# Weighting the identity by Gelu and gate on VectorE, one row late, in a two-block transformer kernel

**Profiler page.** One profiled execution on the slowest core, in us unless ns is written; L12 is line 12 of the kernel. 1 busy time (PEld: TensorE's weight loads), 2 busy tenths in 40 slices (PEclk: granted clock), 3 DMA queues, 4 the chain that ended last, 5 costly groups with the idle time before them and its releaser, 6 DMA issues.

```text
span 1423.4 us, 22109 instructions
## 1 busy us (share of the span) xinstructions
PE 1292.6 (91%) x8556; PEld 906.2 (64%) x8556; DVE 831.7 (58%) x1896; ACT 609.8 (43%) x1432; POOL 538.2 (38%) x374
## 2 busy tenths in 40 slices
PE   7999999999999999999998999999877787787786
PEld 6888897788999999997896544444222232222232
DVE  3865200355457873477446776667776666677754
ACT  3210221256566665553453544444443444444433
POOL 1100000004878888750042443443444434433331
PEclk9999999999999999999999999999999999999999
DMA  6332321334555556542368999999999999999995
GB/s 239 119 120 92 103 78 59 103 104 148 178 162 186 187 180 196 173 134 90 135 232 343 383 422 420 421 420 422 420 422 421 421 412 422 422 421 422 419 411 242
DMA packets 67653, 381.05 MB, mean 268 GB/s; under 512 B 7521, under 2 KB 7649, under 8 KB 34529
## 3 DMA queue, kind: packets, MB, share of 16 engines
q0 software_dynamic: 36864, 268.45, 45.7%
q1 hardware_dynamic: 29808, 107.49, 23.0%
q10 hardware_dynamic: 880, 3.76, 0.7%
HBM read 378.63 MB, written 1.05 MB: 267 GB/s over the span
## 4 chain that ended last, share of the span: by engine, by line
PE 61%; DMA 26%; ACT 7%; DVE 3%; issue 2%; POOL 1%; DVEq 0%; POOLq 0%; ACTq 0%
PE bank L420 25%; DMA arena_block<-in_experts,arena_block 25%; PE bank L1005 11%; PE bank L454 4%; PE bank L965 3%; PE bank L472 3%; PE bank L418 2%; PE bank L436 1%; PE bank L835 1%; PE bank L505 1%; ACT arena_block L1475 1%; ACT L1463 1%; ACT L1469 1%; ACT arena_block L1473 1%; PE bank L531 1%
## 5 line engine op out<-in xcount | busy, mean ns | idle before, releaser
L1005 PE MATMUL bank<-arena_block 128*128 128x512 f32 x1024 | 495.7, 619 | 101.4 <-ACT arena_block L1475 101.1
L1005 PEld LDWEIGHTS bank<-arena_block 128*128 128x128 f32 x1024 | 183.6, 193 | 401.6 <-ACT arena_block L1475 244.3
L2164 DVE SCALAR_TENSOR_TENSOR ring<-arena_block 128x1024 f32<-128x1024 f32 x256 | 313.2, 1225 | 197.7 <-DMA arena_block<-in_experts,arena_block 161.5
L2220 POOL TENSOR_TENSOR w_lo<-ring,w_hi 128x1024 fp32r<-128x1024 f32 x108 | 262.2, 2447 | 432.3 <-ACT w_hi L1064 432.0
L2236 POOL DMA_INDIRECT arena_block<-in_experts,arena_block x256 | 265.1, 1036 | 392.5 <-PE bank L1005 359.3
L1469 ACT ACTIVATE arena_block<-arena_block 128x1 f32<-128x1 f32 x256 | 51.8, 202 | 324.9 <-DVE ring L2164 323.4
L1064 ACT ACTIVATE w_hi<-ring 128x1024 fp32r<-128x1024 f32 x108 | 113.6, 1054 | 59.1 <-PE bank L454 28.8
L420 PE MATMUL bank<-h_norm,ring 128*128 128x256 f32 x480 | 112.9, 390 | 0.0
L420 PE MATMUL bank<-arena_mix,ring 128*128 128x256 f32 x480 | 109.6, 384 | 1.9 <-DMA const<-in_const 1.9
L420 PE MATMUL bank<-x_hi,w_hi 128*128 128x256 f32 x384 | 109.2, 284 | 1.6 <-POOL w_lo L2220 1.5
L420 PE MATMUL bank<-x_lo,w_hi 128*128 128x256 f32 x384 | 108.7, 283 | 0.0
(11 more groups left out here) (491 smaller groups left out, 2019.3 us busy)
## 6 DMA issues: line engine op xcount, KB each, us to landing
ring<-in_pages SPq DMA_DIRECT2D x189, 512.0 KB, 3.6
late<-in_pages SPq DMA_DIRECT2D x11, 512.0 KB, 6.1
arena_block<-in_experts,arena_block POOLq DMA_INDIRECT x256, 15.2
x_res<-in_xT SPq DMA_DIRECT2D x2, 512.0 KB, 5.0
arena_mix<-in_memT ACTq DMA_DIRECT2D x1, 1024.0 KB, 10.2
arena_block<-in_subkT ACTq DMA_DIRECT2D x1, 1024.0 KB, 4.9
out_tok<-arena_block SPq DMA_DIRECT2D x4, 256.0 KB, 4.9
const<-in_const ACTq DMA_DIRECT2D x1, 974.5 KB, 7.6
```

The lines of the kernel that those rows point to most:

```text
L1005: last = mm(bank[2 * tt + j][:, :], diag[:, slot, :], uv[slot][:, D + j * 512:D + (j + 1) * 512], start=False, stop=stop)
L2164: stt(junk[r % 2], uv[s][:, 0:D], 1.0, htok[:, tt, :], ALU.mult, ALU.mult, accum_out=e_act[:, s:s + 1])\
L2220: nc.gpsimd.tensor_tensor(w_lo[:, slot, :], ring[:, slot, :], w_hi[:, slot, :].bitcast(F32), ALU.subtract)\
```

**Old kernel.**

| what | value |
|---|---|
| time, median of 3 runs | 1425.15 us (1423.94 to 1429.97) |
| the profiled execution's own time | 1425.18 us |
| its span in the trace | 1423.4 us |
| mean granted TensorE clock, share of full speed | 0.988 |
| GpSimd gathers | 256, 268.45 MB, from 760.2 us to 1398.5 us |
| median time from issue to landing of a gather | 15.2 us |

**Computes.**

```python
sc, p = lax.top_k(cand, PEER_TOPK)
eidx = jnp.take_along_axis(cidx, p, axis=-1)
gates = jax.nn.softmax(sc, axis=-1)
ue = u[eidx]
ve = v[eidx]
act = jax.nn.gelu(jnp.einsum('td,thkd->thk', xb, ue).astype(jnp.float32), approximate=False)
return jnp.einsum('thk,thkd->td', (gates * act).astype(x.dtype), ve)
```

**Change tried.** The second and third operation of ScalarE's `gelu` go, with their waits. VectorE gets one operation for each row, `weighted(n)`: it waits for `gelu_ready`, and multiplies the identity by two columns, Gelu and gate, straight into `diag`. In VectorE's program `weighted(n - 1)` stands behind the dot of row n and ahead of the ranking part of that row; the last one stands alone behind all rows.

```diff
         def gelu(n):
 
-            s, tt, m = n % UVS, n // P, n % P
+            s = n % UVS
             act.wait_ge(S("dot_ready"), n + 1)
             A_(e_gelu[:, s:s + 1], e_act[:, s:s + 1], ACT.Gelu).then_inc(S("gelu_ready"), 1)
-            if m % TOPK == 0:
-                act.wait_ge(S("gates_ready"), n // TOPK + 1)
-            act.wait_ge(S("gelu_ready"), n + 1)
-            A_(e_act[:, s:s + 1], e_gelu[:, s:s + 1], ACT.Copy, scale=gate_p[:, tt, m:m + 1]).then_inc(S("weight_ready"), 1)
-            act.wait_ge(S("weight_ready"), n + 1)
-            A_(diag[:, s, :], ident, ACT.Copy, scale=e_act[:, s:s + 1]).then_inc(S("diag_ready"), 1)
...
+        def weighted(n):
+
+            s, tt, m = n % UVS, n // P, n % P
+            dve.wait_ge(S("gelu_ready"), n + 1)
+            ts(diag[:, s, :], ident, e_gelu[:, s:s + 1], gate_p[:, tt, m:m + 1], ALU.mult, ALU.mult).then_inc(S("diag_ready"), 1)
+
         def experts(j):
...
                     .then_inc(S("dot_ready"), 1)
+                if n:
+                    weighted(n - 1)
                 if j == 0 and r < PARTS // 2:
...
+        weighted(2 * P - 1)
         y_mean(1)
         y_out(1)
```

**Forecast.** The prediction took the DMA, at 2.49 us a row, to bound the rows. It added 2.0 (start) + 0 (middle) + 1.1 (end) = +3.1 us to 1425.18, giving 1428.3 us, range 1424.0 to 1437.

**Outcome.** About level: a run takes 0.48% more time than it did.

The changed kernel takes 1432.66 us in the median of 5 runs (1432.11 to 1434.61), against 1425.15 for the kernel before. The ratio is 1.0048, with a 95% interval of 1.0037 to 1.0059, that is +6.8 us (5.3 to 8.4); the two medians alone lie 7.5 apart. The profiled execution took 1432.73 us over a span of 1430.9. The forecast was 1428.3, +3.1.

A forecast was written before the change was run, and what follows sets the result against it.

The forecast's parts named there:

- The sum: Whole kernel: 2.0 us at the first rows, 0 in the middle, 1.1 behind the last dot, +3.1 us in all.
- The bounds of the known terms alone: Whole kernel: lowest and highest total of the counted losses, 0 + 0.9 and 3.1 + 1.3, giving 1426.1 to 1429.6 us.
- the first rival: Blocks with queries and the change of halves: gathered rows land too late, up to 1.8 us each, 1440.9 us; chance 11%.
- What goes: ScalarE loses two operations a row, 178 us of busy time; not the bound, so counted as nothing.
- What comes: One VectorE operation a row, 0.34 us (0.29 to 0.40), about 0.26 of its time, fitting in 0.65 us of waiting.
- What moves: Each row's diagonal waits for the next row's dot: matmuls and gathers 1.8 us later, hidden by the queue of gathers.
- The start: First rows, short gather queue: the delay is not hidden, TensorE 3.1 us late at row 4; 2.0 us taken as lost.
- The end: Behind the last dot: the last two rows' matmuls follow it, so the end comes 1.1 us later (0.9 to 1.3).
- VectorE as the bound by waiting out gather issues (2): All rows: the new operation costs over 0.65 us a row beside gather issues; 1440 to 1560 us; chance 5%.
- The loop's latency (3): About 240 rows: 1.8 us more over 8 slots sets the pace, 0.23 us a row, +54, 1482 us; chance 3%.
- Faster (4): Some ten rows of the start: shorter path where rows landed early, 0.8 us less a row, 1417 us; chance 3%.
- nothing at the start (5): First rows: no measurable loss, only 1.1 us behind the last dot, 1426.3 us; 78% together with the main case.

**Why the prediction was right or wrong.**

The sign and the range held (1424.0 to 1437.0). The sum, +3.1, was under half of the measured +6.8, in the main for a term that it lacked: 2.0 to 2.9 us of the difference of 3.7. What is left (0.8 to 1.7) isn't located. The bounds of the known terms alone, 1426.1 to 1429.6, miss the measured 1432.7. It lies in the range because that had been widened for the milder half of the first rival, which did not come: that is luck.

- *What goes* (178 us of ScalarE, counted at nothing): right. It lost 178 us and no run shows a gain from it.
- *What comes* (0.34 us, hidden in 0.65 us a row): price right, 0.345. VectorE's waits for landings shrank from 149.4 to 98.6 us (820 to 1400 us) and the DMA stayed the bound. But an operation is also an instruction, and in the sum's "2.0 + 0 + 1.1" the middle was put at nothing: the profile lists the fetches of VectorE's instructions among the packets of the DMA engines that set the pace, and from row 55 on nearly each of them comes with a step of the landings. This is the step that failed. Its size is 2.0 to 2.9 us of 575.75 in the profiles, 1.7 by the runs with the operation alone, and with one idle instruction a row 2.1 by the runs but 1.1 to 2.0 by the profile's middle. The same number of instructions without any operation gave the same step rows.
- *What moves* (lag of 1.8 us, hidden between start and end): right. Landing 13.5 us as forecast, at least 10.0 (forecast 9.7 behind the queries); the lag alone left the middle at 573.38; with four slots it came out as 92 us.
- *The start* (+2.0): the size is right, +2.1, the mechanism only in part. "So the wait is normally over" failed once, and there for 5.1 us: I had checked Gelu against table loads, and not against the takes that ScalarE makes in the same order and that wait for TensorE. TensorE's lateness came as worked out (3.0 us at row 4, forecast 3.1). But the lag alone costs 1.0 there, the operation alone 0.2, and with no lag at all, the operation behind the row's own ranking part, the start took 71.23, as in the change. So the agreement of 2.0 with 2.1 is in part luck. How the rest divides is open, since moving the take only moved the wait, and standing directly behind the own dot was worse still.
- *The end* (+1.1): right, +1.0.
- *Rivals.* Slots running dry behind the queries (1): no; the stretch from 900 us kept 421 GB/s. VectorE as the bound by waiting out gather issues (2): no. The mean is 345 ns and the longest 403; 65 of the 256 ran wholly inside a gather's issue, and those took 342 ns in the mean and 346 at most. The Trainium skill (SBUF — State Buffer, section "Who interferes with whom") has GpSimd and VectorE in a two-port mode exclude each other for a whole instruction; in this trace the new operation shows no such time beside the gathers' issues, as L2147 had shown none. The loop's latency (3): no with 8 slots; with 4 it was so. Faster (4): no, and nothing at the start (5): no, it lost 2.1.

**What to carry to other kernels.**

Where slots are released early enough for a queue to form, a longer path from landing to release costs nothing until the queue is gone: read the time from issue to landing against its smallest, and pay for the lag only at the start and the end. Before an operation is put behind a wait on another engine, list everything that stands ahead of the awaited instruction on that engine, and what those wait for: here it was a take that waited for TensorE, and VectorE stood for 5.1 us (what that cost in the end isn't shown). In a stretch where the DMA is the bound, an instruction of VectorE in an unrolled loop can have a price besides its time: here 8.7 us for 1024 that do nothing, 8.5 ns each. Nothing like it was seen for ScalarE, which lost 512 operations without a gain; no run tests that by itself.

**What the runs showed of the hardware that was not expected.**

In a stretch with all 16 DMA engines busy, the landings step back by 0.9 to 1.0 us each time, and the steps follow the number of VectorE's instructions: every 22 to 25 rows in the kernel before, 19 to 20 with one instruction a row more, 13 with four more. At the steps stands a fetch of 8 KB that took 324 to 338 ns, one for each 128 instructions of VectorE; the others, of 309 to 321 ns, made none of their own in the kernel before and in the changed one. 1024 instructions that do nothing cost 8.7 us. The steps stand at the same rows in two profiles of one program.
